# Narrow matrix products: high parts of both halves first, then the low parts of both

### What does this kernel compute?

```python
# first block, two layers; the second layer's tokens are 256 wide
parts_l = jnp.split(hl @ w_in[l], SPLIT_POINTS, axis=-1)
out_l   = concatenate([y_conv, y_attn, y_pool], axis=-1) @ w_out_l
# second block
z = rms_norm(x, norm_mix_g) @ w_in
a = merge_heads(a) @ w_proj_a
bfx = merge_heads(bfx) @ w_proj_b
merged = jax.nn.sigmoid(g_a) * a + jax.nn.sigmoid(g_b) * bfx
x = x + merged @ w_out
x = x + jnp.square(jax.nn.relu(rms_norm(x, norm_mlp_g) @ w_up)) @ w_down
```

### Which lines change?

In narrow and pair units PE now goes twice through the two halves. The first pass waits for `hi_done` of a half and multiplies its eight `w_hi` tiles; the second waits for `lo_done` of a half and multiplies its eight `w_lo` tiles. `half_used` is still announced at the end of a half's low products, which for the first half now lies behind the high products of the second. The matmuls, their operands and their number are the same; wide units keep their order.

```diff
-                for g in range(2):
-                    pe.wait_ge(lo_done, 2 * unit.number + g + 1)
-                    if g == 0:
-                        (waits for the bank and for stages before)
-                    if g == 1 and halfway:
-                        halfway()
-                    n = 2 * unit.parity + g
...
-                        for kk in range(KT // 2):
-                            k = 8 * g + kk
-                            if kk % 2 == 0:
-                                pe.wait_ge(x_full, 16 * phase + k + 2)
-                            pe.matmul(b[:, :].rearrange("p (a t) -> p a t", a=2), w_hi[:, n, P * kk:P * (kk + 1)],
-                                      tile(k)[:, :, 0:TOK], start=kk == 0 and (g == 0 or apart), stop=False)
-                        for kk in range(KT // 2):
-                            ins = pe.matmul(b[:, 0:TOK], w_lo[:, n, P * kk:P * (kk + 1)], tile(8 * g + kk)[:, 0, 0:TOK],
-                                            start=False, stop=kk == KT // 2 - 1 and (g == 1 or apart))
-                    ins.then_inc(half_used, 1)
+                for g in range(2):
+                    pe.wait_ge(hi_done, 2 * unit.number + g + 1)
+                    if g == 0:
+                        begin()
+                    elif halfway:
+                        halfway()
+                    for kk in range(KT // 2):
+                        k = 8 * g + kk
+                        if kk % 2 == 0:
+                            pe.wait_ge(x_full, 16 * phase + k + 2)
+                        pe.matmul(banks_of[g][:, :].rearrange("p (a t) -> p a t", a=2),
+                                  w_hi[:, 2 * unit.parity + g, P * kk:P * (kk + 1)], tile(k)[:, :, 0:TOK],
+                                  start=kk == 0 and (g == 0 or apart), stop=False)
                 for g in range(2):
                     pe.wait_ge(lo_done, 2 * unit.number + g + 1)
...
+                    for kk in range(KT // 2):
+                        ins = pe.matmul(banks_of[g][:, 0:TOK], w_lo[:, 2 * unit.parity + g, P * kk:P * (kk + 1)],
+                                        tile(8 * g + kk)[:, 0, 0:TOK], start=False,
+                                        stop=kk == KT // 2 - 1 and (g == 1 or apart))
                     ins.then_inc(half_used, 1)
```

More of the change, by code:

```diff
@@ L1858, in product, with begin @@
                 tile = operand if callable(operand) else lambda k: operand[:, k]
+                apart = mode == "pair"
+                banks_of = [bank, att[unit.bank] if apart else bank]
+                def begin():
+                    if unit.fixed == PAIRS + 1:
+                        pe.wait_ge(mod_done, TURNS)
+                    elif not unit.early(V_UNITS[0] + 1):
+                        pe.wait_ge(z_full, unit.taken + 1 - unit.back)
+                    if unit.fixed == W_IN1 + V_UNITS[1]:
+                        pe.wait_ge(mod_done, TURNS + 1)
+                    if unit.fixed == W_IN1 + V_UNITS[1] + 1:
+                        pe.wait_ge(v_out, 8 + 4)
+                    if unit.fixed == W_IN2 + V_UNITS2:
+                        pe.wait_ge(v_out, 16 + 4)
@@ new lines, in wide_half @@
+                def wide_half(g):
+                    n = 2 * unit.parity + g
+                    for kk in range(KT // 2):
+                        k = 8 * g + kk
+                        if kk % 2 == 0:
+                            pe.wait_ge(x_full, 16 * phase + k + 2)
+                        hi = w_hi[:, n, P * kk:P * (kk + 1)]
+                        lo = w_lo[:, n, P * kk:P * (kk + 1)]
+                        pe.matmul(bank[:, :], hi, tile(k)[:, 0, :], start=k == 0, stop=False)
+                        pe.matmul(bank[:, :], hi, tile(k)[:, 1, :], start=False, stop=False)
+                        ins = pe.matmul(bank[:, :], lo, tile(k)[:, 0, :], start=False, stop=k == KT - 1)
+                    ins.then_inc(half_used, 1)
@@ new lines, in product @@
+                if mode == "wide":
+                    for g in range(2):
+                        pe.wait_ge(lo_done, 2 * unit.number + g + 1)
+                        if g == 0:
+                            begin()
+                        elif halfway:
+                            halfway()
+                        wide_half(g)
+                    return
+                for g in range(2):
+                    pe.wait_ge(hi_done, 2 * unit.number + g + 1)
+                    if g == 0:
+                        begin()
+                    elif halfway:
+                        halfway()
+                    for kk in range(KT // 2):
+                        k = 8 * g + kk
+                        if kk % 2 == 0:
+                            pe.wait_ge(x_full, 16 * phase + k + 2)
+                        pe.matmul(banks_of[g][:, :].rearrange("p (a t) -> p a t", a=2),
+                                  w_hi[:, 2 * unit.parity + g, P * kk:P * (kk + 1)], tile(k)[:, :, 0:TOK],
+                                  start=kk == 0 and (g == 0 or apart), stop=False)
@@ L1872, in product @@
-                    if g == 1 and halfway:
-                        halfway()
-                    n = 2 * unit.parity + g
-                    if mode == "wide":
-                        for kk in range(KT // 2):
-                            k = 8 * g + kk
-                            if kk % 2 == 0:
-                                pe.wait_ge(x_full, 16 * phase + k + 2)
[L1880 to L1887, removed]
-                        for kk in range(KT // 2):
-                            k = 8 * g + kk
-                            if kk % 2 == 0:
-                                pe.wait_ge(x_full, 16 * phase + k + 2)
-                            pe.matmul(b[:, :].rearrange("p (a t) -> p a t", a=2), w_hi[:, n, P * kk:P * (kk + 1)],
-                                      tile(k)[:, :, 0:TOK], start=kk == 0 and (g == 0 or apart), stop=False)
-                        for kk in range(KT // 2):
-                            ins = pe.matmul(b[:, 0:TOK], w_lo[:, n, P * kk:P * (kk + 1)], tile(8 * g + kk)[:, 0, 0:TOK],
-                                            start=False, stop=kk == KT // 2 - 1 and (g == 1 or apart))
```

### What did one profiled run look like?

The page is one execution under the profiler, slowest core; times in us unless marked ns, Lnnn a source line. Parts: engine busy times, 40 slices in busy tenths (PEclk is TensorE's granted clock), DMA queues, the critical chain, the costliest instruction groups (busy, mean ns, idle before and its releaser), DMA issues.

```text
span 2937.4 us, 42546 instructions
## 1 busy us (share of the span) xinstructions
PE 2904.9 (99%) x15850; PEld 2404.4 (82%) x15850; DVE 1868.0 (64%) x3041; ACT 1306.3 (44%) x1997; POOL 108.0 (4%) x162
## 2 busy tenths in 40 slices
PE   8999999999999999999999999999999999999998
PEld 6777777777788788888887888888888888888887
DVE  3355544554677737777885677778877556565566
ACT  3433322332423534444555444445655445354455
POOL 0000010101000001111000000000000000000000
PEclk9999999999999999999999999999999999999999
DMA  9844343434365324344444444444555555555555
GB/s 383 344 183 163 147 169 145 164 152 170 138 226 219 123 101 148 128 146 155 158 166 159 172 172 158 174 160 168 191 183 199 191 190 190 194 183 196 186 197 190
DMA packets 76377, 527.48 MB, mean 180 GB/s; under 512 B 8864, under 2 KB 11168, under 8 KB 13632
## 3 DMA queue, kind: packets, MB, share of 16 engines
q1 hardware_dynamic: 72448, 513.83, 47.7%
q0 software_dynamic: 2912, 9.57, 0.9%
q10 hardware_dynamic: 864, 1.94, 0.2%
HBM read 523.22 MB, written 2.10 MB: 179 GB/s over the span
## 4 chain that ended last, share of the span: by engine, by line
PE 94%; DVE 3%; ACT 1%; DMA 1%; issue 1%; ACTq 0%; POOLq 0%; POOL 0%; DVEq 0%
PE bank L1892 26%; PE bank L1895 14%; PE bank L1882 9%; PE bank L1883 9%; PE bank L1884 9%; PE bank L2295 4%; PE bank L2297 4%; PE bank L2296 4%; PE bank L1928 2%; PE bank L1930 2%; PE bank L1929 2%; PE bank L1941 2%; PE bank L2069 1%; PE bank L2104 1%; DVE w_lo L1105 1%; PE bank L1994 1%
## 5 line engine op out<-in xcount | busy, mean ns | idle before, releaser
L1105 DVE TENSOR_TENSOR w_lo<-raw,w_hi 128x1024 fp32r<-128x1024 f32 x784 | 946.8, 1224 | 554.8 <-ACT w_hi L608 553.2
L608 ACT ACTIVATE w_hi<-raw 128x1024 fp32r<-128x1024 f32 x784 | 822.4, 1057 | 721.5 <-DMA raw<-stream 284.7
L1882 PE MATMUL bank<-x,w_hi 128*128 128x512 f32 x1120 | 442.4, 395 | 1.2 <-DVE x L1185 1.2
L1883 PE MATMUL bank<-x,w_hi 128*128 128x512 f32 x1120 | 436.3, 390 | 0.0
L1884 PE MATMUL bank<-x,w_lo 128*128 128x512 f32 x1120 | 436.3, 390 | 0.0
L621 ACT ACTIVATE z<-bank 128x512 f32<-128x512 f32 x256 | 153.2, 598 | 426.5 <-PE bank L1895 270.7
L1892 PE MATMUL bank<-xs,w_hi 128*128 128x512 f32 x1184 | 304.9, 397 | 0.8 <-DVE xs L1185 0.8
L1882 PEld LDWEIGHTS bank<-x,w_hi 128*128 128x128 f32 x1120 | 210.2, 188 | 84.3 <-issue 41.6
L1892 PE MATMUL bank<-mlp_x,w_hi 128*128 128x512 f32 x1024 | 257.1, 393 | 0.0
L1884 PEld LDWEIGHTS bank<-x,w_lo 128*128 128x128 f32 x1120 | 210.3, 188 | 44.7
L1892 PEld LDWEIGHTS bank<-xs,w_hi 128*128 128x128 f32 x1184 | 213.0, 189 | 41.1 <-DVE xs L1185 2.3
(11 more groups left out here) (338 smaller groups left out, 3574.0 us busy)
## 6 DMA issues: line engine op xcount, KB each, us to landing
raw<-stream SPq DMA_DIRECT2D x488, 1024.0 KB, 4.8
res<-tokens POOLq DMA_DIRECT2D x8, 512.0 KB, 9.1
work<-tokens POOLq DMA_DIRECT2D x16, 256.0 KB, 3.1
out<-res SPq DMA_DIRECT2D x8, 256.0 KB, 2.4
gain_sb<-final_gain ACTq DMA_DIRECT2D x1, 1024.0 KB, 6.6
table_sb<-tables ACTq DMA_DIRECT2D x1, 640.0 KB, 4.1
pool_sb<-pool_w POOLq DMA_DIRECT2D x8, 64.0 KB, 5.0
work<-lam_in POOLq DMA_DIRECT2D x1, 256.0 KB, 10.3
```

The lines of the kernel that those rows point to most:

```text
L608: own.inc(act.activation(w_hi[:, 2 * unit.parity + g, :], raw[:, unit.slot, g * HALF:(g + 1) * HALF], ACT.Copy), hi_done, 2 * unit.number ...
L1105: own.inc(dve.tensor_tensor(w_lo[:, n, :], raw[:, unit.slot, g * HALF:(g + 1) * HALF], w_hi[:, n, :].bitcast(F32), ALU.subtract), lo_done, ...
L1882: pe.matmul(bank[:, :], hi, tile(k)[:, 0, :], start=k == 0, stop=False)
L1883: pe.matmul(bank[:, :], hi, tile(k)[:, 1, :], start=False, stop=False)
```

### How fast was the old version?

| what | value |
|---|---|
| time, median of 3 runs | 2940.38 us (2939.29 to 2942.01) |
| span of the profiled execution, first to last instruction | 2937.4 us |
| its own time | not given beside the span |
| PE busy | 2904.9 us, 99% |
| PE weight loads busy | 2404.4 us, 82% |
| DVE busy | 1868.0 us, 64% |
| ACT busy | 1306.3 us, 44% |
| mean DMA rate | 180 GB/s |
| mean granted TensorE clock | 0.997 |

### What did the forecast say?

The prediction took PE's own rate to bound the narrow units, 5.58 us each without a gap. About 0 us gained, 2 us lost at changes of stage and about 1 given back made +1 us, 2941 us, range 2934 to 2948.

### Faster or slower?

The kernel now needs 0.64% more time.

The changed kernel takes 2957.91 us (2957.41 to 2958.60) against 2939.84 us before (four runs of each): ratio 1.0064, 95% interval 1.0051 to 1.0076, 18 us slower. The profiled execution has a span of 2955.9 us, 18.5 us more than before. PE is busy 2907.1 us of it, 2.2 us more, and idle 48.8 us, 16.3 us more: the loss is nearly all waiting.

The account below looks back on a forecast made before the run.

Parts of the forecast that it names:

- PE has no wait for the low parts to save, and the products take the same time.: Narrow units on PE: matmuls unchanged, high products wait for x and xs, not for `w_lo`; about 0 us gained.
- The release moves by 1.84 us, and ACT copies the bank 0.04 us late.: Narrow unit's first half: released 4.63 us after the unit's start, not 2.79; ACT's rounding ends 0.04 us late for the copy.
- DVE gets the first half later, but its result is needed only 3.68 us into the unit after next.: DVE in narrow units: later first half, result needed only behind both runs of high products, 3.68 us into the unit.
- Only some four changes of stage lie on a chain through ACT and DVE, for 2 us, of which a shorter wait for low parts gives back 1.: Some four changes of stage: a quarter of 1.84 us lost at each, 2 us, about 1 given back; sum +1 us.
- The way to a slower end: 0.12 us in each of some 100 units, 2952 us.: Attention work beside some 100 narrow units: DVE passes the delay on, PE waits 0.12 us each, +12 us; slower: 0.16.

### Why was the prediction wrong?

The prediction said 2941 us (2934 to 2948), with 0.70 for no change; the kernel took 2957.91 us, 18 us more than before. The main cause is the later release of a unit's first half of the weights: ACT and DVE, which work in program order, now stand at that half while the epilogue of the unit in hand (adding up and scaling its result for the attention work) waits behind it, and in the attention stages that delay reaches PE. With the release moved to the later place alone, and the products in their old order, the kernel took 2953.43 us, 13.6 us more than before; with the split waits alone it took 2940.20 us, no more than before.

- *PE has no wait for the low parts to save, and the products take the same time.* Right. High and low products of a unit take 5.56 us after and 5.58 us before, and the split waits alone gave a ratio of 0.9999.
- *The release moves by 1.84 us, and ACT copies the bank 0.04 us late.* Right as far as it went. In the MLP after the change ACT rounds from 2266.91, and the copy of the bank follows at 2267.95, 0.11 us after the unit's end at 2267.84; before, a copy began 0.04 us after its unit's end (1815.31 and 1815.27).
- *DVE gets the first half later, but its result is needed only 3.68 us into the unit after next.* This is the step that failed. It asked when PE needs `w_lo`, and not what stands behind `w_lo` on DVE, and so put the loss inside the stages at nothing. Behind it stands the epilogue of the unit that has just ended. Before, in one unit of the second block, DVE was through with `w_lo` early and waited 0.97 us for the bank's copy; after, rounding (1.07 us) and subtraction (1.23 us) begin only 0.95 us before the unit's end, and the epilogue of the same unit starts 1.62 us behind that end instead of 0.67 us. The Trainium skill has the order as a rule: on the page "PSUM — Partial Sum Buffer", section "Engine vs sequencer instructions", the queues of ScalarE and VectorE are called strict FIFO. The trace agrees: in that unit DVE stood idle 2.14 us ahead of `w_lo`, and the small copy behind it (line 1083), whose products PE had ended at 1822.68, did not run before 1829.71. When ACT and DVE came to that half behind the epilogue, in the second block's input stage alone, the epilogue began 0.67 us behind the unit's end again and the stage went from 408.7 to 401.5 us (402.6 before), although the weights were then made later still. For layer 2 this order was not turned round; there the same cause is argued from the waits that the late release alone brought (7.7 of its 13.6 us fell there).
- *Only some four changes of stage lie on a chain through ACT and DVE, for 2 us, of which a shorter wait for low parts gives back 1.* Wrong in place. There was slack for the delay in each head, but not for all of it: with the release 0.92 us late the kernel took 2939.34 us, no loss; 1.84 us late, each of the eight heads of the second block lost 0.71 us, and layer 2 had nine waits of up to 0.8 us where there was one. Nothing came back: with the split waits alone 1.5 us of waiting for `w_lo` in layer 2 became waiting for x. The waits for the gates and in layer 2's attention, 12.6 us in the trace after against 0.8 us before, are two thirds of the loss.
- *The way to a slower end: 0.12 us in each of some 100 units, 2952 us.* The mechanism, DVE in order passing the delay to the attention work, was the right one; its price was taken from ACT alone, the 0.12 us by which rounding ends behind the unit, without the 1.23 us of DVE behind it, and it was spread over some 100 units where the trace has 17 waits. That its 2952 us came near 2957.91 us is in part luck. It got a chance of 0.16.
- A second cause was not thought of. Where a stage opens, DVE is still making the operand's last tiles when PE starts. In the old order eight low products, 0.95 us, are done before PE comes to those tiles; in the new order they are left for after. With the three opening units back in the old order PE's waits for the operands of the output product, the MLP and layer 2's output were 1.0, 1.0 and 0.5 us shorter, 2.5 us in all. The kernel then took 2953.09 us, 4.8 us less, but the intervals overlap, and part of that was the clock; the stage lengths (output product 91.5 to 90.4 us, MLP up to its first down unit 94.7 to 93.8 us) carry this.

13.6 us and 2.5 us leave about 2 us of the 18, less than the interval of the comparisons. In the profiled executions TensorE's clock at the end of layer 2 is as large. There PE runs products of one column and other small ones around a wait (1.0 us before, 1.4 us after the change), and the granted clock falls to 0.50, which is 1.2 GHz: before from 1529 to 1531 us and in part of the us on either side, after from 1536 to 1542 us and in part of the us on either side. Over the 20 us from 1515 us the mean was 0.91 before, over the 25 us from 1520 us 0.86 after; against the full 2.4 GHz that is a loss of 1.8 and 3.5 us, 1.7 us apart. PE's busy time over the kernel grew by 2.2 us with the same products. It is not shown that the change causes it: with the late release alone, and with the three opening units in the old order, the wait was 1.4 us as well, and the clock there did not fall. The two repairs, the half behind the epilogue and the old order in the opening units, were not run together; each alone took 2953 us, still 13 us over the kernel before.

On the page "Perfetto Trace Analysis", section "Identifying Performance Opportunities", the Trainium skill says that the same gap repeating on the engine that should be saturated can mean too little buffer space for the next tile. The trace agrees in so far as the gap comes back in each of the eight heads (5.4 us in all) and follows from slots that are held longer. But with the same slots, refilled later still, the gap was gone once the refill stood behind the epilogue; a run with more slots was not made.

### What carries over to other kernels?

A consumer that regroups its work without changing it still moves the moment at which it gives a buffer back. Price that moment on the producer's queue: find what stands behind the refill in program order there, and how much idle time lies before that next instruction. Here it was 0.97 us in one unit of the second block; a delay of 0.92 us cost nothing that can be measured, and one of 1.84 us cost 13.6 us over the kernel. If the refill must come later, put it behind the urgent work in the producer's program, and at the opening of a stage keep work in front of the operand that is still being made.

### What was not expected of the hardware?

The loss is not proportional to the delay: 0.92 us of delay in every narrow unit cost nothing that can be measured (ratio 1.0001, 0.9991 to 1.0010), and twice that gave a ratio of 1.0049 (1.0032 to 1.0066). And PE's busy share nearly hides it: 99% before and 98% after. The chain of waits shows it: 94% of it lay on PE before and 84% after.
